# Gate matrices of a mixture-of-experts block: adding the high and low products in PSUM by two 128-column matmuls

**Trace summary.** The page is one execution under the profiler, slowest core; times in us unless marked ns, Lnnn a source line. Parts: engine busy times, 40 slices in busy tenths (PEclk is TensorE's granted clock), DMA queues, the critical chain, the costliest instruction groups (busy, mean ns, idle before and its releaser), DMA issues.

```text
span 2102.6 us, 24350 instructions
## 1 busy us (share of the span) xinstructions
PE 2026.9 (96%) x9168; PEld 1659.1 (79%) x9168; DVE 1281.9 (61%) x2226; ACT 804.1 (38%) x1241; POOL 1037.8 (49%) x481
## 2 busy tenths in 40 slices
PE   7999999899999999999999999999999999999987
PEld 5777788788888787777777877788888888888876
DVE  5456224478996999999999991433333333333343
ACT  5433323333322444434444443433333333333331
POOL 6322344333445776767677674344444444444430
PEclk9999999999999999999999999999999999999998
DMA  5112223222444445445454456866666666576311
GB/s 198 64 61 71 80 91 114 75 93 96 138 148 143 153 170 186 170 166 196 155 197 165 179 180 215 254 196 181 201 189 203 188 193 198 180 209 190 102 39 40
DMA packets 271284, 318.87 MB, mean 152 GB/s; under 512 B 10560, under 2 KB 207168, under 8 KB 268992
## 3 DMA queue, kind: packets, MB, share of 16 engines
q1 hardware_dynamic: 249056, 248.54, 38.0%
q10 hardware_dynamic: 22112, 68.78, 8.3%
HBM read 248.05 MB, written 69.21 MB: 151 GB/s over the span
## 4 chain that ended last, share of the span: by engine, by line
PE 77%; DVE 19%; ACT 1%; POOL 1%; DMA 1%; issue 0%; ACTq 0%; DVEq 0%
PE bank L446 19%; PE bank L447 18%; PE bank L448 18%; PE bank L638 17%; DVE hot L1210 5%; DVE stage L1231 5%; DVE hot L1212 4%; DVE hot L1215 4%; PE bank L542 1%; PE bank L662 1%; PE bank L562 1%; POOL wl L418 1%; PE bank L616 1%; PE bank L532 0%; PE bank L484 0%
## 5 line engine op out<-in xcount | busy, mean ns | idle before, releaser
L418 POOL TENSOR_TENSOR wl<-raw,wh 128x1024 fp32r<-128x1024 f32 x338 | 863.8, 2557 | 991.4 <-ACT wh L728 991.1
L728 ACT ACTIVATE wh<-raw 128x1024 fp32r<-128x1024 f32 x338 | 356.7, 1056 | 482.2 <-PE bank L448 476.4
L638 PE MATMUL bank<-hh,wh 128*128 128x512 f32 x1024 | 407.1, 398 | 24.6 <-POOL hot L425 20.8
L446 PE MATMUL bank<-hh,wh 128*128 128x512 f32 x1056 | 418.9, 397 | 9.0 <-DVE hl L1029 5.1
L447 PE MATMUL bank<-hl,wh 128*128 128x512 f32 x1056 | 413.6, 392 | 0.0
L448 PE MATMUL bank<-hh,wl 128*128 128x512 f32 x1056 | 413.3, 391 | 0.0
L638 PE MATMUL bank<-hl,wh 128*128 128x512 f32 x1024 | 404.2, 395 | 0.0
L638 PE MATMUL bank<-hh,wl 128*128 128x512 f32 x1024 | 401.9, 392 | 0.0
L1256 DVE TENSOR_TENSOR x<-bank,x 128x512 f32<-128x512 f32 x128 | 88.5, 691 | 407.9 <-PE bank L448 407.9
L921 ACT ACTIVATE stage<-bank 128x256 f32<-128x256 f32 x256 | 144.4, 679 | 309.4 <-PE bank L662 242.6
L638 PEld LDWEIGHTS bank<-hh,wh 128*128 128x128 f32 x1024 | 193.6, 189 | 64.4 <-issue 26.0
(11 more groups left out here) (191 smaller groups left out, 2230.7 us busy)
## 6 DMA issues: line engine op xcount, KB each, us to landing
raw<-stream SPq DMA_DIRECT2D x338, 512.0 KB, 3.6
score_dram<-gout ACTq DMA_DIRECT2D x128, 256.0 KB, 2.4
gate_dram<-stage ACTq DMA_DIRECT2D x16, 2048.0 KB, 6.3
gate<-gate_dram SPq DMA_DIRECT2D x32, 1024.0 KB, 8.7
score_in<-score_dram SPq DMA_DIRECT2D x64, 512.0 KB, 5.1
x<-xT SPq DMA_DIRECT2D x4, 512.0 KB, 5.2
outT<-outb SPq DMA_DIRECT2D x8, 256.0 KB, 2.1
keys<-keysT ACTq DMA_DIRECT2D x1, 1024.0 KB, 4.9
```

The source lines that it names most:

```text
L418: nc.gpsimd.tensor_tensor(wl[:, n % SL, :], raw[:, n % RAW, :], wh[:, n % SL, :].bitcast(F32), ALU.subtract).then_inc(lo_done, 1)
L446: nc.tensor.matmul(out, ah, bh, start=start, stop=False)
L638: last = nc.tensor.matmul(psum[u % 2][:], w(weights, U_DENSE + u, c), tokens[:, c, :], start=c == 0 and which == 0, stop=c == DC - 1 and w ...
L728: nc.scalar.activation(wh[:, n % SL, :], raw[:, n % RAW, :], ACT.Copy).then_inc(hi_done, 1)
```

**Timings so far.**

- profiled execution: 2104.31 us, span 2102.6 us, mean granted clock 0.988
- TensorE matmuls busy: 2026.9 us (96%)
- VectorE / ScalarE / GpSimd busy: 1281.9 / 804.1 / 1037.8 us
- chain that ended last: PE 77%, DVE 19%
- gate matmuls L662: 512 of 128x256, 282 ns each, first start 682.5, last 1273.8 us
- high copies L921 (ScalarE): 256 of 128x256, 144.4 us, 679 ns each
- additions L1231 (VectorE): 256 of 128x256, 163.2 us, 688 ns each
- one-hots L1210, L1212, L1215 (VectorE): 1317, 1164 and 1177 ns each between 750 and 1250 us

**Computes.**

```
v1, i1 = lax.top_k(s1, 16)
v2, i2 = lax.top_k(s2, 16)
...
top_s, top_j = lax.top_k(cand_s, 16)
ids = jnp.take_along_axis(cand_i, top_j, axis=-1)     # i1 * 128 + i2
gates = jax.nn.softmax(top_s, axis=-1)
...
act = jax.nn.gelu(einsum('td,thkd->thk', h, u[ids]))
out = einsum('thk,thkd->td', gates * act, v[ids])
```

**Modification.** Each token's two products now go to the same 128 columns of one PSUM bank, by two matmuls of 128 columns with the same weights: the first starts the sum, the second adds to it. Four tokens fill one bank of 512 columns; a quad takes one bank of four in place of two banks of six. ScalarE copies the whole bank to `stage` with one instruction and signals `quad_out`; VectorE's additions and the semaphore between the two engines go.

```diff
+GATE_BANKS = 4
...
-                bank = psum[2 + 2 * (q % 3) + k // 2]
-                small = nc.tensor.matmul(bank[:, k % 2 * 2 * NK:(k % 2 + 1) * 2 * NK], hot2[:, q % HOTS, k, :],
-                                         hot1[:, q % HOTS, k].rearrange("p s n -> p (s n)"), start=True, stop=True)
+                out = psum[2 + q % GATE_BANKS][:, k * NK:(k + 1) * NK]
+                for part in range(2):
+                    small = nc.tensor.matmul(out, hot2[:, q % HOTS, k, :], hot1[:, q % HOTS, k, part, :],
+                                             start=part == 0, stop=part == 1)
...
-                if q >= 3:
-                    pe.wait_ge(quad_out, q - 2)
+                if q >= GATE_BANKS:
+                    pe.wait_ge(quad_out, q + 1 - GATE_BANKS)
...
-                for half in range(2):
-                    parts = psum[2 + 2 * (q % 3) + half][:].rearrange("p (t s a) -> p t s a", t=2, s=2)
-                    at = QUAD * k + 2 * half
-                    out = nc.scalar.activation(stage[:, chunk % 2, :, at:at + 2].rearrange("p a t -> p t a"),
-                                               parts[:, :, 0, :], ACT.Copy)
-                out.then_inc(high_out, 1)
+                nc.scalar.activation(stage[:, chunk % 2, :, QUAD * k:QUAD * (k + 1)].rearrange("p a t -> p t a"),
+                                     psum[2 + q % GATE_BANKS][:].rearrange("p (t a) -> p t a", t=QUAD),
+                                     ACT.Copy).then_inc(quad_out, 1)
...
-                dve.wait_ge(high_out, q + 1)
-                for half in range(2):
-                    parts = psum[2 + 2 * (q % 3) + half][:].rearrange("p (t s a) -> p t s a", t=2, s=2)
-                    at = QUAD * k + 2 * half
-                    sums = stage[:, chunk % 2, :, at:at + 2].rearrange("p a t -> p t a")
-                    out = nc.vector.tensor_tensor(sums, parts[:, :, 1, :], sums, ALU.add)
-                out.then_inc(quad_out, 1)
```

More of the change, by code:

```diff
@@ L293, in peer_block_kernel @@
         equal_ready = sem("equal_ready")
-        high_out = sem("high_out")
         high_ready = sem("high_ready")
@@ L1221, in _ @@
             for q in range(QUADS):
-                chunk, k = divmod(q, GT // QUAD)
                 dve.wait_ge(quad_done, q + 1)
```

**Outcome.** Change in run time: +0.82%.

The changed kernel took 2121.79 us (median of 4 runs, 2119.76 to 2123.55) against 2104.3 us before: a ratio of 1.0082, with a 95% interval of 1.0064 to 1.0099. It is slower by 17.5 us.

The account below looks back on a forecast made before the run. TensorE was to bound the gate stage in VectorE's place: about 490 + 512 x 0.23 = 608 us plus a few microseconds of waits, ending 16 to 22 us later. With nothing taken back behind it: 2123 us, range 2108 to 2138.

Parts of the forecast that it names:

- VectorE set the pace before: Gate stage, about 592 us: VectorE full at 99.91 of 100 us, TensorE close behind; some 42 us idle or lower-clock time.
- the change frees those 35 us and pays more than that on TensorE: Gate stage: some 42 us can be freed, but doubled gate matmuls and weight loads cost TensorE 54 to 63 us more.
- a few microseconds of waits: Gate stage: added to TensorE's new floor of about 608 us; given no exact size.
- the stage ends 16 to 22 us later: Gate stage, ending at 1273.8 us before: floor of about 608 us plus waits makes it end 16 to 22 us later.
- a load of float32r weights might follow in 0.06 us: Gate matmuls, strongest way to the other side: pair costs one wide matmul, stage about 555 us, kernel 2068; faster 0.16 overall.
- a 128-column float32r matmul might stream slower than a wide one: Gate matmuls: slower streaming per column would cost far more; called a smaller chance, without a number.
- nothing behind the stage takes it back: Value stage, after the gate stage: TensorE alone runs there, so the 16 to 22 us delay stays.

Follow-up runs that it names:

- the last experiment: Changed kernel with small matmuls loading 64 weight columns in place of 128, and a score matmul between the two of each token: 2122.35 us.

**Why the prediction was right.**

It forecast 2123 us, within 2108 to 2138, slower with a chance of 0.77; the kernel took 2121.79 us, 17.5 us more than before.

**The main cause.** A gate matmul costs TensorE the time of one full weight load, not that of its columns, and the change doubles the gate matmuls from 512 to 1024. The load of the weights behind a small matmul begins when that matmul begins and takes 0.11 us for 128 columns. A 256-column matmul streams about as long and hides it; a 128-column one does not. The kernel before with the split alone, nothing else changed, took 2122.3 us, the whole of the slowdown. In the changed kernel, moving only 64 columns in place of 128 changed nothing (2120.4 us); loading only 64 columns of weights in each small matmul brought it to 2096.0 us, since one of the exposed loads of each pair was then short (0.06 us); and with the same short weights but a score matmul between the two small ones, so that every exposed load was a full one, it was back at 2122.4 us (every load behind a small matmul took 0.11 us there).

The Trainium skill, "TensorE: Matmul & The Clock Gate", section "LDWEIGHTS (loading the stationary operand)", gives a load's time in ns as its columns divided by 1.2; an estimate from it is 107 ns for 128 and 53 ns for 64 columns. These runs agree: 0.11 and 0.06 us between starts. The Trainium skill, "TensorE: Matmul & The Clock Gate", section "Back-to-back issue gap", gives about 81 ns per matmul of 128 columns in a stream of loads and matmuls; these float32r matmuls took 0.11 us each, and the measurement decides.

**That VectorE set the pace before: right.** With its additions left out and the wide matmul kept, the kernel took 2070.0 us, 34.9 us less, and TensorE was busy for 100.00 of 100 us in the gate stage. The prediction had 42 us there. That was too much, as it took the score matmuls at 0.227 us each; in the kernel without the additions they start 0.230 us apart, and the stage took 556.7 us, not 550.

**That the change frees those 35 us and pays more than that on TensorE: right.** The gate stage went from 591.3 us (VectorE's pace) past 556.7 us (TensorE's, with wide matmuls) to 606.2 us (TensorE's, with split ones). Priced at 0.23 us a pair of small matmuls, the stage was forecast at 608 us plus a few microseconds of waits; TensorE has no wait in it after the change. The prediction gave 54 to 63 us to the extra matmuls and 42 us to what is freed; the stages measure 49.5 us (606.2 - 556.7) and 34.6 us. Both were too high mainly because the stage with wide matmuls was put at 550 us and not 556.7; the forecast did not hang on that number, as it went from the measured stage of the kernel before to the 608 us.

**That the stage ends 16 to 22 us later: just missed.** Its last gate matmul started 15.4 us later (1289.2 against 1273.8 us), as the few microseconds of waits did not occur. The other 2.1 of the 17.5 us lie behind the stage, where the prediction had nothing; no run tells what they are, and single runs of the changed kernel differ by 3.8 us. So it is in part luck that the total came within 2 us of the forecast.

**That a load of float32r weights might follow in 0.06 us, so that a pair costs what one wide matmul does (2068 us): not so.** The full loads stand 0.11 us apart in the changed kernel, as the plain float32 ones did that the price was taken from; only loads of 64 columns stood 0.06 apart.

**That a 128-column float32r matmul might stream slower than a wide one: not so.** With 64 columns of weights the score matmul's load began 0.06 us after the first small matmul, when the second one started; so 128 columns streamed in no more than that, and the wide matmul's 256 took 0.11 us. Halving the columns gained nothing.

**That nothing behind the stage takes it back: right.** The value matmuls (the stage that follows) started 15.5 us later, and the kernel ended 17.5 us later.

**What went wrong behind the prediction** was an expectation for one of the experiments: halving the weights of both small matmuls was to bring 54 us and brought 26. It priced each small matmul by its own load. What counts is the load of whatever comes next, and the load of the first small matmul hides under the long score matmul ahead of it.

**What to carry to other kernels.**

Price a short matmul by the weight load of the matmul that follows it: here a matmul of 64 or 128 columns cost 0.11 us when a load of 128 columns followed it, and one of 256 columns 0.11 to 0.12 us. So splitting the wide matmul in two with the same weights doubled its price, though the columns stayed the same. Work moved from a full engine to the one close behind it is worth only the gap between the two (35 us here, from the stage with the additions left out), and the new limit must be summed with the added instructions before the move is made. Where a few short idle times of TensorE are followed by stretches at the lower clock, count both in what their removal would bring: before the change the recorded waits of the score matmuls were 24.6 us, and 34.6 us of the stage came free.

**What the runs showed that was not expected.**

- The split alone and the whole change gave the same stage to 0.1 us (606.2 us), although VectorE was at 92% in one and at 66% in the other: an engine at 92% of a stretch cost nothing.
- A score matmul behind a small one is recorded as starting 0.06 us after it and lasting 0.45 in place of 0.39 us. The weight loads, 0.11 us apart (906.98 and 907.09 in the last experiment), suggest that it really began about 0.05 us after its recorded start; the price of a pair is read from the loads, not from the first matmul behind it.
- Score matmuls with no gate matmul near them start 0.227 us apart in the changed kernel (905.94 after 904.35 us, 7 steps) and 0.230 in the kernel with wide ones and no additions (865.14 after 862.38 us, 12 steps). Over 2160 of them that is some 6 us. Two kernels with split matmuls and half the weights are at 0.230 too, averaged over the stage from their starts, so the splitting alone does not explain it. No run tells what makes the difference.
